# Causal mask of the diagonal score tiles: set by GpSimd in the probability tile instead of a masking matmul

## The edit

For the 256 diagonal steps the masking matmul is gone. S is cut in two: the first 128 columns with 69 rows (row 68, new, adds -30000 where the query lies in the lower and the key in the upper 64 of the tile), the rest with 68 rows. After the exponential GpSimd zeroes what lies above the diagonal in PT with one `affine_select` of 128x128. V is cut too: its matmuls for the columns right of the diagonal tile go where V went, and the one with the masked columns is put off until just before V of the next step, where it waits for GpSimd. `const_rows` gets four more memsets for row 68, two in q_aug and two in k_aug, ahead of those it had.

```diff
...
 
 
     pt_after = {}
+    held_back = []
     step_no = {"n": 0}
     last_step = {}
     last_sample = {}
...
                 add("S", n=n, c=c, qb=qb, hh=hh, i=i, lo=lo, diag=i >= 4 * qb, bank=st["b"],
                     free=list(emptied[st["b"]]))
 
-            def E(lo=lo, st=st):
+            def E(i=i, lo=lo, st=st):
                 exp_of(st["n"], st, lo=lo, hi=512)
+                if i >= 4 * qb:
+                    add("mask", n=st["n"], pt=st["pt"], lo=lo)
 
             def V(i=i, lo=lo, st=st):
                 if i == 0:
                     box["o"] = nxt_of("o", O_BANKS)
                     box["free"] = list(emptied[box["o"]])
-                add("V", n=st["n"], c=c, qb=qb, hh=hh, i=i, lo=lo, pt=st["pt"], bank=box["o"],
-                    free=box["free"] if i == 0 else [])
+                jd = lo // 128
+                if i < 4 * qb:
+                    add("V", n=st["n"], c=c, qb=qb, hh=hh, i=i, js=range(4), pt=st["pt"], bank=box["o"],
+                        first=i == 0, masked=False, end=True, free=box["free"] if i == 0 else [])
+                    pt_after[st["pt"]] = ("V", st["n"])
+                    return
+                if jd < 3:
+                    add("V", n=st["n"], c=c, qb=qb, hh=hh, i=i, js=range(jd + 1, 4), pt=st["pt"], bank=box["o"],
+                        first=i == 0, masked=False, end=False, free=box["free"] if i == 0 else [])
+                held_back.append(lambda: V_masked(i, jd, st))
+
+            def V_masked(i, jd, st):
+                add("V", n=st["n"], c=c, qb=qb, hh=hh, i=i, js=[jd], pt=st["pt"], bank=box["o"],
+                    first=False, masked=True, end=True, free=[])
                 pt_after[st["pt"]] = ("V", st["n"])
                 if i == nt_ - 1:
                     if hh == 0:
...
         target = csum[c] * min(1.0, done_w / (wsum[c] * 0.97))
         while side_q and done_c + side_q[0][0] * 0.5 <= target:
             done_c += side_one()
+        while held_back:
+            held_back.pop(0)()
         V_()
         if c < 7 and (n == 6 or (n > 8 and all_steps[n - 6][0] != c and all_steps[n - 5][0] == c)):
             row_loads(c + 1)
+    while held_back:
+        held_back.pop(0)()
     while side_q:
         tick()
         side_one()
...
                         pe.wait_ge(dve_done, ("q", c, qb))
                         pe.wait_ge(row_in[st], ("k", c))
                     bank_free(t)
-                    ins = mm(PB[b][:, lo:512], lhsT=k_aug[st][0:68, hh, i * 128:(i + 1) * 128],
-                             rhs=q_aug[st][0:68, hh, q0 + lo:q0 + 512], start=True, stop=not t["diag"])
                     if t["diag"]:
-                        ins = mm(PB[b][:, lo:lo + 128], lhsT=ident_bf[:], rhs=maskneg[:], start=False, stop=True)
+                        ins = mm(PB[b][:, lo:lo + 128], lhsT=k_aug[st][0:69, hh, i * 128:(i + 1) * 128],
+                                 rhs=q_aug[st][0:69, hh, q0 + lo:q0 + lo + 128], start=True, stop=True)
+                        lo += 128
+                    if lo < 512:
+                        ins = mm(PB[b][:, lo:512], lhsT=k_aug[st][0:68, hh, i * 128:(i + 1) * 128],
+                                 rhs=q_aug[st][0:68, hh, q0 + lo:q0 + 512], start=True, stop=True,
+                                 skip_group_check=t["diag"])
                     ins.then_inc(*pe_done.mark(("S", t["n"])))
                 elif k == "V":
-                    c, qb, hh, i, lo, b = t["c"], t["qb"], t["hh"], t["i"], t["lo"], t["bank"]
+                    c, qb, hh, i, b = t["c"], t["qb"], t["hh"], t["i"], t["bank"]
                     pe.wait_ge(dve_done, ("v", c, i // 4))
                     bank_free(t)
-                    pe.wait_ge(act_done, ("exp", t["n"]))
+                    if t["masked"]:
+                        pe.wait_ge(pool_done, ("mask", t["n"]))
+                    else:
+                        pe.wait_ge(act_done, ("exp", t["n"]))
                     ov = PB[b][:, 0:264].rearrange("p (j d) -> p j d", j=4)
-                    for j in range(lo // 128, 4):
+                    for j in t["js"]:
                         ins = mm(ov[:, j, 0:65], lhsT=PT[t["pt"]][:, j * 128:(j + 1) * 128],
-                                 rhs=v_ext[c % 2][:, i, hh, 0:65], start=i == 0 and j == 0, stop=i == 4 * qb + j,
-                                 skip_group_check=True)
-                    ins.then_inc(*pe_done.mark(("V", t["n"])))
+                                 rhs=v_ext[c % 2][:, i, hh, 0:65], start=t["first"] and j == t["js"][0],
+                                 stop=i == 4 * qb + j, skip_group_check=True)
+                    if t["end"]:
+                        ins.then_inc(*pe_done.mark(("V", t["n"])))
                 elif k == "SS":
                     c, s, part, b = t["c"], t["s"], t["part"], t["bank"]
                     qa, ka = q_aug[c % 2], k_aug[c % 2]
...
                             pool.wait_ge(stg_out[("x", i)], (("ks", 0, 2), ("vs", 0, 2), ("ks", 0, 3), ("vs", 0, 3))[i])
                         pool.wait_ge(act_done, ("mod", 1, 3, 7))
                         pool.wait_ge(dve_done, ("flf", 4))
+                    halves = lambda a: a[64:69, :, 0:NPR].rearrange("p h (i x t) -> p h i x t", x=2, t=64)
+                    for x_ in range(2):
+                        own()
+                        end(g.memset(halves(q_aug[st])[:, :, :, x_, :].bitcast(F32),
+                                     bfpair((MASKVAL, 0.0)[x_])), ("q_half", st, x_))
+                        own()
+                        end(g.memset(halves(k_aug[st])[:, :, :, x_, :].bitcast(F32),
+                                     bfpair((0.0, 1.0)[x_])), ("k_half", st, x_))
                     own()
                     end(g.memset(q_aug[st][64:68, :, :].bitcast(F32), bfpair(1.0)), ("q_one", st))
                     own()
...
                     g.dma_start(out=kc_aug[0:64, :, :, :].rearrange("p s h t -> p (s h t)"),
                                 in_=kcT[c * 64:(c + 1) * 64, :]).then_inc(*kc_in.mark(c))
                     g.dma_start(out=SCR[:, 0:2048], in_=vc[c * 128:(c + 1) * 128, :]).then_inc(*vst_in.mark(c))
+                elif k == "mask":
+                    pt = PT[t["pt"]][:, t["lo"]:t["lo"] + 128]
+                    pool.wait_ge(act_done, ("exp", t["n"]))
+                    end(g.affine_select(out=pt, in_=pt, pattern=[[1, 128]], compare_op=ALU.is_ge, fill=0.0, base=0,
+                                        channel_multiplier=-1), ("mask", t["n"]))
                 elif k == "f_sum":
                     tb = t["tb"]
                     t0, n = TBS[tb]
```

## What the kernel has to compute

```python
F = jnp.cumsum(jnp.concatenate([past_logf, logf], axis=-1), axis=-1)
s = jnp.einsum('bhqd,bhkd->bhqk', qb, k_all, preferred_element_type=jnp.float32) * scale
s = s + (Fqb[..., :, None] - F[..., None, :])
s = jnp.where(k_pos[None, :] <= qpb[:, None], s, -jnp.inf)     # causal, per frame
p = jax.nn.softmax(s, axis=-1)
return jnp.einsum('bhqk,bhkd->bhqd', p.astype(v_all.dtype), v_all)
```

## The kernel as it stood

| what | value |
|---|---|
| median of 3 runs | 1861.12 us |
| profiled execution: its own time, and the span of its slowest core | 1857.25 us, 1855.7 us |
| cores' spans, granted clocks | 1850.3 to 1855.7 us, 0.989 to 0.997 |
| busy in the span: TensorE, VectorE, ScalarE, GpSimd | 1785.0, 753.0, 760.6, 240.5 us |
| 700 to 900 us (inside the attention): TensorE, VectorE, ScalarE, GpSimd | 199.28, 106.15, 121.19, 7.97 of 200 us |
| masking matmuls L1193, first and last start | 256, at 602.2 and 1284.2 us |
| waits of TensorE from 600 to 1290 us | 2.7, 1.8, 1.3 and 1.0 us, for ScalarE twice, VectorE, a DMA |
| `affine_select` of a 128x128 bf16 tile on GpSimd (L1764, once) | 292 ns |

### One profiled run, no edit

One profiled execution on the slowest core, in us unless ns is written; L12 is line 12 of the kernel. 1 busy time (PEld: TensorE's weight loads), 2 busy tenths in 40 slices (PEclk: granted clock), 3 DMA queues, 4 the chain that ended last, 5 costly groups with the idle time before them and its releaser, 6 DMA issues.

```text
span 1855.7 us, 35662 instructions; the slowest of 8 cores (1850.3 to 1855.7 us)
## 1 busy us (share of the span) xinstructions
PE 1785.0 (96%) x13269; PEld 953.6 (51%) x13269; DVE 753.0 (41%) x1405; ACT 760.6 (41%) x1492; POOL 240.5 (13%) x316
## 2 busy tenths in 40 slices
PE   3899999999998999999999999999999999999997
PEld 1345545555454565656565665665444444544444
DVE  1343233212367454555555455544642223322245
ACT  2563100111366666656566655665751110011132
POOL 1012000110247100000000000001520000000041
PEclk9999999999999999999999999999999999999999
DMA  9803603895227231323332222333232210422113
GB/s 174 206 5 60 108 1 47 139 167 87 69 103 170 49 85 36 84 38 83 54 81 59 69 58 62 70 118 78 83 69 35 35 29 1 80 35 35 18 46 147
DMA packets 42383, 137.92 MB, mean 74 GB/s; under 512 B 5570, under 2 KB 7972, under 8 KB 39116
## 3 DMA queue, kind: packets, MB, share of 16 engines
q0 software_dynamic: 25456, 81.03, 26.1%
q1 hardware_dynamic: 16760, 54.62, 8.3%
HBM read 180.18 MB, written 36.22 MB: 117 GB/s over the span
## 4 chain that ended last, share of the span: by engine, by line
PE 89%; DMA 4%; ACT 2%; POOL 2%; issue 1%; DVE 1%; DVEq 0%; POOLq 0%; ACTq 0%; SPq 0%
PE pb L1120 33%; PE pb L1149 21%; PE pb L1138 18%; PE pb L1190 6%; PE pb L1202 4%; PE pb L1162 3%; DMA RG<-w_ada 2%; DMA wsall<-w1i 1%; ACT H L1303 1%; PE pb L1193 1%; PE pb L1096 1%; ACT scr L1287 1%; DMA RX<-xT 1%; PE pb L1256 0%; PE pb L1223 0%
## 5 line engine op out<-in xcount | busy, mean ns | idle before, releaser
L1120 PE MATMUL pb<-H,wsall 128*128 128x512 bf16 (+1 forms) x3488 | 646.9, 348 | 9.7 <-DMA wsall<-w1i 5.4
L1149 PE MATMUL pb<-H,wsall 128*128 128x512 bf16 (+1 forms) x2240 | 491.8, 346 | 4.8 <-ACT RX L1328 4.1
L1120 PEld LDWEIGHTS pb<-H,wsall 128*128 128x128 bf16 x3488 | 312.4, 98 | 342.3 <-issue 18.4
L1386 ACT ACTIVATE RG<-pb 128x512 bf16<-128x512 f32 (+3 forms) x688 | 344.5, 532 | 170.9 <-PE pb L1193 75.7
L1138 PE MATMUL pb<-RG,wsall 128*128 128x512 bf16 (+1 forms) x2080 | 386.7, 348 | 0.3
L1316 ACT ACTIVATE tw<-pb 128x512 bf16<-128x512 f32 (+1 forms) x218 | 115.5, 531 | 618.1 <-PE pb L1120 610.3
L1473 DVE TENSOR_TENSOR RG<-pb,tw 128x512 bf16<-128x512 f32 (+1 forms) x218 | 132.8, 611 | 477.9 <-PE pb L1120 430.2
L1138 PEld LDWEIGHTS pb<-RG,wsall 128*128 128x128 bf16 x2080 | 186.6, 98 | 197.5 <-issue 3.1
L1149 PEld LDWEIGHTS pb<-H,wsall 128*128 128x128 bf16 x2240 | 193.5, 97 | 159.6 <-issue 8.9
L1190 PE MATMUL pb<-RX 68*128 68x512 bf16 (+3 forms) x640 | 214.7, 348 | 2.7 <-ACT RX L1350 2.7
L1202 PEld LDWEIGHTS pb<-RX,RG 128*128 128x128 bf16 x2176 | 138.9, 97 | 107.1 <-issue 5.9
(11 more groups left out here) (125 smaller groups left out, 977.8 us busy)
## 6 DMA issues: line engine op xcount, KB each, us to landing
wsall<-w_in POOLq DMA_DIRECT2D x32, 512.0 KB, 6.6
wsall<-w_ada POOLq DMA_DIRECT2D x28, 512.0 KB, 12.2
wsall<-w1i POOLq DMA_DIRECT2D x22, 512.0 KB, 13.2
wsall<-w2i POOLq DMA_DIRECT2D x22, 512.0 KB, 9.5
RX<-xT SPq DMA_DIRECT2D x4, 2048.0 KB, 11.2
xs<-RX SPq DMA_DIRECT2D x4, 2048.0 KB, 7.6
kT<-RX SPq DMA_DIRECT2D x32, 256.0 KB, 2.0
vo<-RX SPq DMA_DIRECT2D x32, 256.0 KB, 2.4
```

Of the source, the lines that this page charges most:

```text
L1120: ins = mm(PB[b][:, 0:n], lhsT=v[:, a, i, :], rhs=H[:, i, t0:t0 + n], start=i == 0, stop=i == 7)
L1149: ins = mm(PB[b][:, 0:n], lhsT=v[:, t["half"], i, :], rhs=H[:, i, t0:t0 + n], start=i == 0, stop=i == 7)
L1386: actv(out=PT[t["pt"]][:, lo:hi], in_=PB[t["bank"]][:, lo:hi], func=AF.Exp).then_inc(*act_done.mark(("exp", t["n"])))
```

## Measured

Change in run time: +0.34%.

The changed kernel takes 1865.80 us (median of 8 runs, 1864.04 to 1866.26), the kernel before 1860.08 us on the same chips (median of 8). The ratio is 1.0034, interval 1.0025 to 1.0043: some 6 us slower, small but clear. In one of the eight executions of the kernel before, the cores of a die ran at a lower clock (1972.18 us); medians here stand over all runs of a kernel (without that one it would be 1859.04 us), ratios leave such executions out.

A forecast was written before the change was run, and what follows sets the result against it. TensorE was taken to bound the attention, busy 199.28 of 200 us. The sum was 1861.1 - 14 (matmuls) + 11 (stall) + 1.7 (clock) + 0.5 (last mask) = 1860.3 us; predicted 1860 us, range 1851 to 1866.

The forecast's parts named there:

- the stall: At the first held-back V, TensorE stands still 12 us for GpSimd's first mask; +11 us after a 1.0 us row-load wait.
- The wait for row loads of 1.0 us: At the first masked V, 1.0 us of the 12 us standstill was a wait that TensorE had anyway.
- The half clock: After the standstill at the first mask, a lower granted clock as after a 1.3 us pause: +1.7 us.
- what leaves its queue there is gained in full: In the attention, bound by TensorE: removing 256 masking matmuls at 0.055 to 0.06 us gives about 14 us.
- Cutting S in two: At the diagonal steps: columns stay as they are and the second half's weights load under the first, so no cost.
- the last masks: At the attention's end, the last masked V has nothing behind it to hide exponential and mask: +0.5 us.
- the rival explanation: From the experiments: loss spread over 256 diagonal steps by extra waits, S split or holding back; no chance given.
- no change that counts: Whole kernel, called the likeliest case: time within 0.3% of the kernel before, chance 0.59.

## Afterwards

### Why the prediction was wrong: right about the stall, 5 us too hopeful about the gain

**The main cause of the outcome.** The changed kernel is 5.7 us slower (1865.8 against 1860.1 us). The first masked V matmul waits 12.79 us for GpSimd (11.6 to 13.8 over the cores, 12.7 on the mean), which sets the constant rows for the second set of buffers ahead of the first mask, and the array works at half clock on both sides of that pause. From the first score matmul to the first V of the sample steps (those of the running streams' new frames) the kernel takes 23.7 us where it took 9.6 (means of eight cores). With those constant rows put after the first eight masks, and nothing else changed, this stretch takes 15.3 us and the kernel 1858.9 us, level with the kernel before on the same chip (ratio 1.0010, 0.9987 to 1.0033). This loss of 14.1 us is larger than what the missing matmuls gave, 7.6 us in the middle of the attention (from the first sample V in the first chunk to the last in the last chunk: 617.7 us before, 610.1 after).

**The stall was foreseen, in part by luck.** The prediction read from GpSimd's timeline that its constant rows end at 611.33 us, added 4.2 us for four new memsets and 0.9 for a delay handed down from the memsets at the first set, and had TensorE stand still for 12 us. Measured: 4.25 us for the memsets, and a stall of 12.7 us on the mean. Two misses cancel in it. From the first score to the end of the constant rows GpSimd took 9.5 us before and 15.7 after (means), so about 2.0 us and not 0.9 were handed down; and TensorE came to that V 2.5 to 4.1 us after the first score, 3.5 on the mean, and not 2.7. The wait for row loads of 1.0 us that was set against the stall was there on three of eight cores only, 0.3 us on the mean.

**The half clock was about right in size, not in its premise.** It was put at 1.7 us, from a stretch of 6 us at clock 0.74 after a pause of 1.3 us, read on one core (core 1 had 1.00 in the same 6 us). The loss works out as some 2.1 us on the mean: the stretch grew by 14.1, of which 12.7 are the stall, less 0.3 for the row loads and 0.4 for eight masking matmuls. That it follows from the long stall is not shown: with the stall cut to 3.9 us, the stretch less its stall was 11.4 us, where it was 11.0. Half clock also came before the stall, and in the kernel before as well: on core 1 a side unit of four 512-column matmuls took 1.91 us instead of 1.03 in both, after a pause of 2.68 us for ScalarE.

**The step that failed is "what leaves its queue there is gained in full", 14 us for 256 masking matmuls.** For the 224 in the middle that is 12.3 us, and 7.6 were gained. Where the 4.7 us went shows best in six chunks of the middle, with 192 of the matmuls, in which the clock is full on every core: 527.34 us before and 520.77 after, a gain of 6.6 where 10.5 were forecast. Four things came off it.
- Each matmul was worth less than its slot of 0.055 to 0.06 us. With all left out, and neither masks nor held-back matmuls nor a split in their place, these chunks took 518.2 us: 9.2 us less, 48 ns each. Waits for the exponential grew from 1.7 to 2.3 us in the whole attention; what the rest is was not found.
- Cutting S in two was taken as free and costs 0.7 us (518.9 against 518.2), 5 ns for each of 144 extra matmuls. The Trainium skill (TensorE: Matmul & The Clock Gate, Back-to-back issue gap) gives the distance between isolated matmuls at full clock as the columns over 2.4 plus 2.5 ns, and for a stream with weight loads about 81 ns for 128 columns and 131 ns for 512. In this stream the slots are 0.06 us for 128 columns and 0.22 for 512, so they agree with the first and not with the second. An estimate from its 2.5 ns for the price of one more cut is half of the 5 ns measured.
- Holding the masked V back by a step was not priced at all, and costs 1.2 us: 520.1 us with it and 518.9 without, both with no mask. It ends each head one step later. VectorE then divides the head's output just before it copies the next chunk's keys, ScalarE evicts the same bank later, and TensorE waits 0.4 to 0.5 us for a bank in six chunks (2.7 us in all, of which 1.2 remain in the sum).
- GpSimd's masks themselves cost 0.7 us there (520.8 against 520.1 with the masks left out), though the profile lists no wait of TensorE for GpSimd in these chunks; how they do was not found.

**At the end of the attention** 0.5 us was set for the last masks. TensorE waits twice, 0.40 and 0.84 us. From the last sample V to the last prompt V the kernel takes 56.0 us as it did, where 54.8 are measured with no masks: 1.2 us, which eats the gain of the 24 masking matmuls there.

**That the loss is spread over the 256 diagonal steps was the rival explanation; it fell, though not in full.** Waits at each diagonal step would have shown as many waits for GpSimd; there are 3. With no matmul held back 19 are listed for 256 steps, so GpSimd's mask is seldom late. But the sides of the change that are spread over the stage do cost: 2.6 us in six chunks for the split, the holding back and the masks together. That lessens the gain; by these sums the kernel would be faster all the same without the 14.1 us of the first steps. The forecast of "no change that counts" had set the stall against a gain of full size.

**The holding back costs less than the wait that it hides.** In the kernel with the constant rows later, taking it away for the last step of each head removed the six waits for ScalarE (core 1) and brought 16 for GpSimd, 0.46 us on the mean; the six chunks went from 520.8 to 525.1 us. Taking it away everywhere gave 525.5 us. The ratios to the kernel before (1.0010, 1.0006 and 1.0016, with intervals that overlap) are too close to tell the three apart; the times of these chunks do, within 0.4 us from core to core.

### What to carry to other kernels

When work moves to an engine that was idle on average, read that engine's order where the first item of the new work falls, and not its busy share: GpSimd was busy for 4% of the stage and cost 12.7 us, by what stood ahead of the first mask. Price the clock around a new pause on its own, and do not expect it back when the pause gets shorter: with 3.9 us of pause it was no less than with 12.7. And a matmul that is issued later to hide one wait also delays whoever waits for its bank, so follow that chain (here division, key copy, eviction, next projection) before calling the delay free. To price an effect of a few ns per step, measure a stretch in which the clock is full on every core, here six chunks, and not the whole kernel.

### What the runs showed of the hardware that was not expected

- A pause of 2.68 us ahead of the first scores was followed by half clock on one core and not on another of the same execution, with the same program: in the kernel before, the second side unit of four 512-column matmuls behind it took 1.91 us on core 1 and 1.02 us on core 3.
- The clock lost around a stall did not grow with its length: the first steps, less the stall, took 11.0 us with a stall of 12.7 us and 11.4 us with one of 3.9 us (means of eight cores; 9.3 us less a wait of 0.3 in the kernel before).
- GpSimd's `affine_select` of 128x128 bf16 took 292 ns alone and also at its median in the attention (188 of them, 282 to 760 ns), but 357 ns on the mean of all 256.
- A memset of 5 partitions by 1024 elements took 0.94 us, one of 4 by 2176 took 1.90 us and one of 128 by 34 took 0.16 us: the time goes with the elements in a partition, and not with the partitions.
